# Gated recurrence: levels up to 16 and the diagonal scored in blocks of 32 keys, kept compact, spread out by ScalarE

## What was changed

Level 0 and the levels 1 to 16 never reach beyond a block of 32 tokens. Their scores are now computed by `near`: four matmuls for a head and tile, each of 32 keys against the 16 (level 0: 32) queries of the same 32 tokens, written to 32 rows of PSUM each. The masks shrink to 32 columns, and VectorE's masked copies go into a compact array `hg_near` (128 x 8 heads x 32 for a tile), which lies in the feed-forward stage's `gate` buffer and is cleared by GpSimd. ScalarE spreads it into `hg_sc` after level 16 (`place_near`, 8 copies) and also copies level 32 (`place_halves`, 8 copies), which VectorE did before; VectorE keeps level 64. `score(5)` moves into the middle of `unit(6, 0)`, and VectorE's split of the weights of slots 2 and 3 for the last units moves behind level 64.

```diff
--- before.py
+++ after.py
@@ -66,7 +66,9 @@
 
 CONSTS = ("ident", "ones", "cum", "neg_suffix", "neg_ones", "before", "before_add", "no_mask", "causal_add", "neg_spread")
 LEVELS = (0, 1, 2, 4, 8, 16, 32, 64)
-LEVEL_AT = (0,) + tuple(P + (P // 2) * n for n in range(len(LEVELS)))
+BLOCK = 32
+NARROW = LEVELS.index(BLOCK)
+LEVEL_AT = (0,) + tuple(BLOCK + (BLOCK // 2) * n for n in range(NARROW))
 HG_ORDER = (1, 0, 2, 3)
 VECTORS_AT = 5
 FOX_COL = (0, 2, 1, 3, 4, 5, 6, 7)
@@ -83,12 +85,14 @@
     }
     consts = np.concatenate([t[n] for n in CONSTS], axis=1).astype(np.float32)
     levels = []
-    for h in LEVELS:
+    i, j = i % BLOCK, j[:, :BLOCK]
+    for h in LEVELS[:NARROW]:
         if h:
             same = (i // (2 * h) == j // (2 * h)) & (i % (2 * h) < h) & (j % (2 * h) >= h)
-            levels.append(same[:, np.arange(P) % (2 * h) >= h])
+            levels.append(same[:, np.arange(BLOCK) % (2 * h) >= h])
         else:
             levels.append(i == j)
+    i, j = np.arange(P)[:, None], np.arange(P)[None, :]
     levels = np.concatenate(levels, axis=1).astype(np.float32)
 
     slopes = 2.0 ** (-8.0 * (np.arange(DA_H) + 1) / DA_H)
@@ -268,6 +272,7 @@
         hg_qrow, hg_o = (region(6144, TILES, D) for _ in range(2))
         hg_tot = region(6144, 2048)
         hg_f, hg_kT, hg_Q = region(8192, TILES, D), region(10240, TILES, D), region(12288, TILES, D)
+        hg_near = gate.rearrange("p t (h n) -> p t h n", h=HG_H)
         hg_sc = region(14336, TILES, HG_H, P)
         hg_sc_flat = region(14336, 2048)
         levels_raw = region(14336, LEVEL_AT[-1])
@@ -352,7 +357,7 @@
         post_half, post_sum = sem("post_half"), sem("post_sum")
         post_sq, post_std = sem("post_sq"), sem("post_std")
         hg_turned, hg_q, hg_sig, hg_k = sem("hg_turned"), sem("hg_q"), sem("hg_sig"), sem("hg_k")
-        hg_kT_ready, hg_qf = sem("hg_kT_ready"), sem("hg_qf")
+        hg_kT_ready, hg_qf, hg_placed = sem("hg_kT_ready"), sem("hg_qf"), sem("hg_placed")
         hg_totaled, hg_upd, hg_scored, hg_masked, hg_crossed, hg_copied = (sem(n) for n in (
             "hg_totaled", "hg_upd", "hg_scored", "hg_masked", "hg_crossed", "hg_copied"))
         hg_out, hg_squared, hg_mean, hg_std, hg_gate = (sem(n) for n in (
@@ -419,6 +424,15 @@
 
             return 1 + 2 * t if n == 1 else 4 + 2 * (n % 2) + t
 
+        def halves_of(n, t):
+
+            h = LEVELS[n]
+            for odd in range(2):
+                for block in range(P // 2 // h):
+                    at, rows = 2 * h * block, 2 * h * block + h * odd
+                    yield (hg_sc[at:at + h, t, odd:HG_H:2, at + h:at + 2 * h],
+                           ps[rows:rows + h, level_bank(n, t), 0:HG_H // 2 * h].rearrange("p (g n) -> p g n", g=HG_H // 2))
+
         def first_slot(st, c):
 
 
@@ -554,6 +568,8 @@
             nc.gpsimd.tensor_copy(levels, levels_raw).then_inc(levels_ready, 1)
             pool.wait_ge(levels_ready, 1)
             nc.gpsimd.memset(hg_sc_flat, 0.0).then_inc(levels_ready, 1)
+            pool.wait_ge(hidden_ready, 2 * NF)
+            nc.gpsimd.memset(gate[:, :, :], 0.0).then_inc(levels_ready, 1)
 
             pool.wait_ge(turned, 4 * (by_name["hg_out"].turned + 1))
             for n in range(ADA_UNITS):
@@ -838,6 +854,19 @@
                 def tile(r, t, h):
                     return r[:, t, h * P:(h + 1) * P]
 
+                def near(n, t, h):
+
+                    width = BLOCK // 2 if n else BLOCK
+                    for at in range(0, P, BLOCK):
+                        rows = slice(at, at + BLOCK)
+                        if n:
+                            queries = tile(hg_Q, t, h)[:, rows].rearrange("p (n two h) -> p n two h", two=2, h=LEVELS[n])[:, :, 1, :]
+                        else:
+                            queries = tile(hg_qT, t, h)[:, rows]
+                        last = nc.tensor.matmul(ps[rows, level_bank(n, t), h * width:(h + 1) * width], tile(hg_kT, t, h)[:, rows], queries,
+                                                start=True, stop=True, skip_group_check=True)
+                    return last
+
                 def narrow(n, t, h):
 
                     size = LEVELS[n]
@@ -863,16 +892,7 @@
                             pe.wait_ge(hg_upd, 4 * (n - 2) + 2 * (t + 1))
                             pe.wait_ge(hg_masked, 2 * (n - 2) + t + 1)
                         for h in range(HG_H):
-                            if n == 0:
-                                to = ps[:, 4 + 2 * t + h // 4, (h % 4) * P:(h % 4 + 1) * P]
-                                rhs = tile(hg_qT, t, h)
-                            elif LEVELS[n] >= 32:
-                                last = narrow(n, t, h)
-                                continue
-                            else:
-                                to = ps[:, level_bank(n, t), h * (P // 2):(h + 1) * (P // 2)]
-                                rhs = tile(hg_Q, t, h).rearrange("p (n two h) -> p n two h", two=2, h=LEVELS[n])[:, :, 1, :]
-                            last = nc.tensor.matmul(to, tile(hg_kT, t, h), rhs, start=True, stop=True)
+                            last = narrow(n, t, h) if n >= NARROW else near(n, t, h)
                         last.then_inc(hg_scored, 1)
 
                 def score_cross():
@@ -885,7 +905,8 @@
                     last.then_inc(hg_crossed, 1)
 
                 def weigh(t):
-                    pe.wait_ge(hg_masked, 2 * (len(LEVELS) - 1) + t + 1)
+                    pe.wait_ge(hg_masked, 2 * NARROW + t + 1)
+                    pe.wait_ge(hg_placed, 4)
                     if t:
                         pe.wait_ge(hg_copied, 1)
                     for h in range(HG_H):
@@ -921,8 +942,7 @@
                 score(3)
                 unit(5, 1)
                 score(4)
-                unit(6, 0)
-                score(5)
+                unit(6, 0, lambda: score(5))
                 score(6)
                 unit(6, 1, lambda: score(7))
                 score_cross()
@@ -1538,6 +1558,19 @@
                         act.wait_ge(split_used[2 * b + 1], st.filled[2 * b + 1] + st.chunks // 2)
                     nc.scalar.activation(hg_g[:, t, b * COLS:(b + 1) * COLS], acc(b, t), ACT.Silu).then_inc(hg_gate, 1)
 
+                def place_near(t):
+                    act.wait_ge(hg_masked, 2 * (NARROW - 1) + t + 1)
+                    for at in range(0, P, BLOCK):
+                        rows = slice(at, at + BLOCK)
+                        last = nc.scalar.copy(hg_sc[rows, t, :, rows], hg_near[rows, t, :, :])
+                    last.then_inc(hg_placed, 1)
+
+                def place_halves(t):
+                    act.wait_ge(hg_scored, 2 * NARROW + t + 1)
+                    for to, got in halves_of(NARROW, t):
+                        last = nc.scalar.copy(to, got)
+                    last.then_inc(hg_placed, 1)
+
                 nxt = following[id(st)]
                 weights(1)
                 keep(0)
@@ -1562,6 +1595,10 @@
                 keep(5)
                 weights(7)
                 gate(6, 0)
+                for t in range(TILES):
+                    place_near(t)
+                for t in range(TILES):
+                    place_halves(t)
                 gate(6, 1)
                 split_hi(0, nxt.filled[0])
                 split_hi(1, nxt.filled[1])
@@ -2151,28 +2188,24 @@
 
                 def masked(n):
                     h = LEVELS[n]
-                    m = levels[:, LEVEL_AT[n]:LEVEL_AT[n + 1]]
                     if n == 0:
-                        dve.wait_ge(levels_ready, 2)
+                        dve.wait_ge(levels_ready, 3)
                     for t in range(TILES):
+                        if n >= NARROW:
+                            for to, got in halves_of(n, t):
+                                last = nc.vector.tensor_copy(to, got)
+                            last.then_inc(hg_masked, 1)
+                            continue
+                        m = levels[:, LEVEL_AT[n]:LEVEL_AT[n + 1]]
                         if n == 0:
                             dve.wait_ge(hg_scored, t + 1)
-                            to, got = hg_sc[:, t, :, :], ps[:, 4 + 2 * t:6 + 2 * t, :].rearrange("p b (h n) -> p (b h) n", h=4)
-                            m_all = m.unsqueeze(1).to_broadcast([P, HG_H, P])
+                            to, got = hg_near[:, t, :, :], ps[:, level_bank(n, t), 0:HG_H * BLOCK].rearrange("p (g n) -> p g n", g=HG_H)
+                            m_all = m.unsqueeze(1).to_broadcast([P, HG_H, BLOCK])
                         else:
                             dve.wait_ge(hg_masked, 2 * (n - 1) + t + 1)
-                            to = hg_sc[:, t, :, :].rearrange("p g (n two h) -> p g n two h", two=2, h=h)[:, :, :, 1, :]
-                            got = ps[:, level_bank(n, t), :].rearrange("p (g n h) -> p g n h", g=HG_H, h=h)
-                            m_all = m.rearrange("p (n h) -> p n h", h=h).unsqueeze(1).to_broadcast([P, HG_H, P // (2 * h), h])
```

(16 more changed lines are left out.)

## The program it belongs to

```python
q, z_f, i, g = jnp.split(h @ w_in, 4, axis=-1)
f = lb + (1.0 - lb) * jax.nn.sigmoid(z_f)
log_f = jnp.log(jnp.maximum(f, MIN_GATE))
k = (1.0 - lb) * jax.nn.sigmoid(-z_f)
q = jax.nn.silu(q); v = i
def step(S, inp):                      # chunks of 64 tokens
    b = jnp.cumsum(lb_c, axis=2)
    o_inter = jnp.einsum('bhtk,bhkv->bhtv', qb * jnp.exp(b), S)
    diff = b[:, :, :, None, :] - b[:, :, None, :, :]
    decay = jnp.where(causal, jnp.exp(jnp.where(causal, diff, 0.0)), 0.0)
    scores = jnp.einsum('bhtk,bhtsk,bhsk->bhts', qb, decay, kb)
    o_intra = jnp.einsum('bhts,bhsv->bhtv', scores, vb)
    ...
o = rmsnorm(o, out_norm_g) * silu(g)
return o @ w_out
```

## The kernel as it stood

| | |
|---|---|
| time, median of 3 | 1600.05 us |
| the profiled execution: time, span | 1602.18 us, 1600.4 us |
| busy: PE, DVE, ACT | 99%, 71%, 51% |
| chain that ended last: PE, DVE, ACT | 95%, 3%, 2% |
| 251 to 325 us (scoring to the gate units), 74.00 us: PE, DVE, ACT busy | 72.59, 59.38, 21.72 us |
| granted PE clock there, DMA share | 1.00, 0.33 |

### One profiled run, no edit

One profiled execution on the slowest core, in us unless ns is written; L12 is line 12 of the kernel. 1 busy time (PEld: TensorE's weight loads), 2 busy tenths in 40 slices (PEclk: granted clock), 3 DMA queues, 4 the chain that ended last, 5 costly groups with the idle time before them and its releaser, 6 DMA issues.

```text
span 1600.4 us, 20855 instructions
## 1 busy us (share of the span) xinstructions
PE 1579.8 (99%) x7549; PEld 1305.9 (82%) x7549; DVE 1139.4 (71%) x1265; ACT 821.3 (51%) x992; POOL 66.7 (4%) x99
## 2 busy tenths in 40 slices
PE   7999999999999999999999999999999999999998
PEld 6888888888888888887888888888887888878887
DVE  5565668868777787777776878688787466775554
ACT  5455563354444544455666444554447566574443
POOL 2000100000000010000000000000000000000000
PEclk9999999999999999999999999999999999999999
DMA  7766753338888598854435988758884454447672
GB/s 248 247 195 216 238 188 113 121 132 273 274 271 270 174 307 262 282 196 171 145 129 173 297 273 271 262 182 286 274 302 153 144 171 144 165 153 217 208 217 86
DMA packets 242396, 337.25 MB, mean 211 GB/s; under 512 B 14185, under 2 KB 180290, under 8 KB 242336
## 3 DMA queue, kind: packets, MB, share of 16 engines
q1 hardware_dynamic: 196288, 281.05, 53.2%
q0 software_dynamic: 11280, 39.56, 6.8%
q10 hardware_dynamic: 34768, 15.83, 4.0%
HBM read 319.62 MB, written 1.05 MB: 200 GB/s over the span
## 4 chain that ended last, share of the span: by engine, by line
PE 95%; DVE 3%; ACT 2%; DMA 0%; issue 0%; SPq 0%; DVEq 0%; ACTq 0%
PE ps L574 28%; PE ps L576 27%; PE ps L575 27%; PE ps L626 4%; PE ps L634 2%; PE ps L875 1%; PE ps L583 1%; DVE w_lo L1870 1%; ACT w_hi L1328 1%; DMA raw<-ffn_w_in_dram 0%; PE ps L1145 0%; PE ps L1007 0%; PE ps L1033 0%; PE ps L808 0%; PE ps L1050 0%
## 5 line engine op out<-in xcount | busy, mean ns | idle before, releaser
L1870 DVE TENSOR_TENSOR w_lo<-raw,w_hi 128x2048 fp32r<-128x2048 f32 x265 | 604.0, 2289 | 199.6 <-ACT w_hi L1328 198.6
L1328 ACT CAST w_hi<-raw 128x2048 fp32r<-128x2048 f32 x265 | 503.9, 1911 | 324.4 <-PE ps L576 287.2
L574 PE MATMUL ps<-w_hi,actT_hi 128*128 128x512 f32 x1456 | 571.8, 393 | 1.2 <-ACT arena L1627 0.7
L576 PE MATMUL ps<-w_hi,actT_lo 128*128 128x512 f32 x1456 | 567.0, 389 | 0.0
L575 PE MATMUL ps<-w_lo,actT_hi 128*128 128x512 f32 x1456 | 566.7, 389 | 0.0
L574 PEld LDWEIGHTS ps<-w_hi,actT_hi 128*128 128x128 f32 x1456 | 273.4, 188 | 60.4 <-issue 3.3
L576 PEld LDWEIGHTS ps<-w_hi,actT_lo 128*128 128x128 f32 x1456 | 273.3, 188 | 57.3
L575 PEld LDWEIGHTS ps<-w_lo,actT_hi 128*128 128x128 f32 x1456 | 273.5, 188 | 55.4
L574 PE MATMUL ps<-w_hi,hT_hi 128*128 128x512 f32 x480 | 187.4, 390 | 0.0
L575 PE MATMUL ps<-w_lo,hT_hi 128*128 128x512 f32 x480 | 186.9, 389 | 0.0
L576 PE MATMUL ps<-w_hi,hT_lo 128*128 128x512 f32 x480 | 186.8, 389 | 0.0
(11 more groups left out here) (277 smaller groups left out, 1149.2 us busy)
## 6 DMA issues: line engine op xcount, KB each, us to landing
raw<-ffn_w_in_dram SPq DMA_DIRECT2D x174, 512.0 KB, 5.0
raw<-ffn_w_out_dram SPq DMA_DIRECT2D x88, 512.0 KB, 4.7
arena<-w_ada_dram POOLq DMA_DIRECT2D x72, 512.0 KB, 5.3
raw<-ffn_w_gate_dram SPq DMA_DIRECT2D x44, 512.0 KB, 4.1
raw<-ffn_w_up_dram SPq DMA_DIRECT2D x44, 512.0 KB, 5.0
raw<-ffn_w_down_dram SPq DMA_DIRECT2D x44, 512.0 KB, 4.4
raw<-w_in_dram SPq DMA_DIRECT2D x40, 512.0 KB, 4.6
raw<-hg_w_in_dram SPq DMA_DIRECT2D x32, 512.0 KB, 4.9
```

Of the source, the lines that this page charges most:

```text
L574: nc.tensor.matmul(to, hi, whi, start=start, stop=False, skip_group_check=True)
L576: return nc.tensor.matmul(to, lo, whi, start=False, stop=stop, skip_group_check=True)
L1328: nc.scalar.copy(w_hi[:, s, :], raw[:, s, :]).then_inc(hi_ready[s], 1)
L1870: nc.vector.tensor_tensor(w_lo[:, s, :], raw[:, s, :], w_hi[:, s, :].bitcast(F32), ALU.subtract)\
```

## A guess before measuring

TensorE was taken to set the pace where the change acts; -11 us on TensorE, -0.5 us of waits and +2 us for the late reduction gave -9.5 us, so 1590.5 us, between 1586.5 and 1595.0.

## Timing with the edit

The edit hardly moved the run time (-0.42%).

| | before | after |
|---|---|---|
| median, 6 runs each | 1600.69 us (1600.03 to 1601.91) | 1594.34 us (1592.83 to 1594.65) |
| ratio | | 0.9958, 95% interval 0.9947 to 0.9969 |
| span of the profiled execution | 1600.4 us | 1592.6 us |
| PE, DVE, ACT busy | 1579.8, 1139.4, 821.3 us | 1568.2, 1128.6, 826.8 us |

The change made the kernel 0.42% faster, about 6.4 us between the medians and 7.8 us between the two profiled spans.

The account below looks back on a forecast made before the run.

Parts of the forecast that it names:

- TensorE's own term: Scoring of levels 0 to 16: 192 matmul records replaced by 768 short ones, saving TensorE about 11 us, all on the path.
- the waits: VectorE's lighter update, score and mask chain keeps up, returning perhaps 1 us at level 32 and its like; summed as -0.5.
- the late reduction: VectorE's reduction after the values' product starts about 3 us late behind two weight splits, delaying output transposes: 1.5 to 2 us.
- TensorE bounds the stretch: In the changed stretch TensorE sets the pace, busy 72.59 of 74.00 us, with VectorE pieces only near levels 32 and 64.
- The pace of the short matmuls: 32-key records run four side by side at 12 ns as at level 32; 14 ns allowed, 10.8 us for 768.
- the work removed: Six levels' 192 matmul records, at 113 ns each, leave TensorE: 21.7 us.
- Nothing else in the term for TensorE: The new scoring's cost on TensorE was taken as 768 records at 14 ns, 10.8 us, with no other cost.
- The strongest rival: Short matmuls in a long run cost 36 ns each, 28 us for 768; time 1608 us; slower given 0.05.

## Looking back

### Why the prediction was right in its direction and 4 us too low

The main cause of the measured gain is that the four 32-key matmuls of a head run side by side because they write four different groups of 32 rows of PSUM. Levels 0 to 16 (level 0 is the diagonal) cost TensorE 21.15 us before (192 records) and 8.07 us of work after (768 records of about 10 ns; one matmul leaves two records). With the same 768 records ordered so that neighbours write the same rows, the work was 21.67 us and the kernel took 1604.47 us, 0.23% more than the one before (1601.47 us in the same session). Without the side-by-side running the change loses.

The Trainium skill, "TensorE: Matmul & The Clock Gate", Part 3, has this as column tiling: outputs in distinct groups of 32 PSUM partitions let matmuls run concurrently, with 2.38 times measured for three tiles. The runs agree, with 21.67 / 8.07 = 2.7 times for four (3.45 us against 1.30 us for one level).

What the profiled spans say of the sum, in TensorE's time from the first record of a stretch to the next product:

| | us |
|---|---|
| levels 0 to 16, records alone: 21.15 to 8.07 | -13.1 |
| gaps within them, 3.98 and 0.23 | +4.2 |
| product unit behind the long gap at half clock: 5.57 to 7.07 | +1.5 |
| level 32 and its wait for VectorE: 1.85 to 0.69 | -1.2 |
| wait for the normalised output: 0.32 to 1.24 | +0.9 |
| sum; the spans differ by -7.8 | -7.7 |

The forecast was -9.5 us. TensorE's own term came to -7.4 us (-13.1 + 4.2 + 1.5) against -11, the waits to -1.2 against -0.5, and the late reduction to +0.9 against +2. So three cautious sizes (2.1, 0.7 and 1.1 us) hid 3.9 of the 5.7 us that the hole and its slow clock cost; that the time came as close as it did is in part this luck. Of the 4 us between the forecast and the measured time 1.7 us lie in this sum; the medians differ by 1.4 us less than the two profiled spans, and the median of the kernel before was 0.6 us higher over six runs than over the three that the forecast started from.

- **TensorE bounds the stretch.** Right. With every masked copy made three times VectorE had 8.3 us more work, and the ratio to the kernel before was 0.9962 against 0.9958. VectorE's cheaper copies did not bring the gain.
- **The pace of the short matmuls, read as 12 ns from level 32's burst and allowed at 14.** Right in its mechanism and on the safe side in size: 10 ns. That made the new scoring 2.7 us cheaper than forecast; the work removed, read as 21.7 us, was 21.15 us, so the term without gaps came out 2.1 us better.
- **Nothing else in the term for TensorE: 768 records times a pace.** This is the step that failed, by 5.7 us. In the only run of 256 records (levels 0 and 1 back to back) TensorE stood for 3.98 us after the 199th, with "issue" as the reason, and the next product unit took 7.07 instead of 5.57 us at a granted clock of 0.54. The strongest rival did say that a long run can't keep the pace of a burst of 32, but as a cost of 36 ns on each record (1608 us); what came is one long hole at one place. With level 0 moved into the middle of the unit ahead, so that the same records come in two runs of 128, the hole and the slow clock were gone and the kernel took 1589.67 us, ratio 0.9929 against 0.9958.
- **About 0.5 us of recovered waits.** Right in kind, too small: TensorE's stretch at level 32 fell by 1.16 us, the 1.00 us wait for VectorE included.
- **1.5 to 2 us given back, because VectorE's reduction for the output's norm now comes late, behind weight splits.** Right in kind; it cost 0.9 us. The reduction started 2.7 us behind the values' product (302.61 to 305.27). That putting the splits back where they were would be faster on the whole was not tried.

What makes the hole is, by all that the traces show, that TensorE outruns the supply of its instructions. The supply itself is not seen, so this is concluded, from five findings:

- **No wait of the kernel stands there.** The hole comes 71 records into level 1, 7 behind the start of its second tile and between the two records of one matmul, while the kernel waits only ahead of a tile's first matmul. The same matmuls with the same waits have no hole when the run is cut in two.
- **It stands at one place in the program**, 57 records before the end of the run: in the kernel after, with the weight loads held back, with the slower order and with the masked copies made three times.
- **The weight loads do not make it, but lengthen it.** It was 2.34 us with none of them moving, and 3.98 us (3.52 us with the masked copies made three times) with 2 MB of them beside it.
- **The stops stand whole multiples of one distance apart.** In the kernel after, the 0.23 us stop in level 16 stands 634 records behind the hole, 5 times 127. With the loads held back, a 0.39 us stop in level 8 stands 507 records behind it, 4 times 127; with the run cut in two a 0.41 us stop stands before the same record. Counted in all TensorE instructions of the trace (weight loads, matmuls and those of its sequencer, which the views leave out) these distances are 1280 and 1023, so 5 and 4 times 256 to within one.
- **Transfers of the kind "instruction" fit.** Between 251 and 325 us the queue that moves them in pieces of 16 KB (q8) has 4 before and 9 after, and TensorE is the engine that got 576 records, each with its weight load, more to do. TensorE went on 1.3 to 1.5 us after the end of one: with the loads held back it ran from 251.90 to 253.34 and TensorE went on at 254.77, in the kernel after from 255.02 to 255.99 and 257.33, with the slower order from 254.42 to 255.39 and 256.90. With the run cut in two it ran from 250.66 to 251.82, ahead of level 1.

The stretch from the hole to the 0.23 us stop, in the kernel after (columns: length, busy time of PE, PEld, DVE, ACT, POOL with the number of instructions, granted PE clock, DMA share, GB/s):

```profile
253.50:284.65 31.15, 27.14 (x634) 22.05 (x634) 21.45 (x40) 8.24 (x5) 0.00 (x0) 0.95 0.38 134
```

It holds 634 matmul records and as many weight loads.

The Trainium skill, "Runtime: NRT & Kernel Launch", Instruction fetch mechanics, says that an engine's instructions come in blocks of 16 KiB, 256 instructions, and that crossing a block is mostly hidden. The transfers agree with the 16 KB, and the distances between the stops with the 256 instructions. That the crossing is hidden holds for most blocks here and not inside the run of 256, where the measured 3.98 us decide, nor for the stops of 0.23 to 0.41 us. As an estimate from that page's block and the trace's 10 ns for a matmul with its weight load: a block lasts 128 x 10 ns = 1.3 us in such a run, less than the 2.3 to 2.9 us that passed from the start of a transfer to the moment at which TensorE went on.

What stays open is how far ahead the fetch begins, why the stop in level 8 costs 0.4 us in two of the kernels and nothing in the kernel after, and whether the clock falls for the idle time alone or also for the run of short matmuls around it: every run here that had the one had the other.

### What to carry to other kernels

A matmul that uses only a 32-wide block of its output can be cut into 32-row pieces that run side by side, if neighbours in program order go to different groups of 32 PSUM rows; with the same pieces in the other order nothing is gained. Read the pace of short matmuls from a burst, but then ask how long the run is and put long work between short runs: here 128 records (1.3 us) between product units lost at most 0.4 us, and 256 back to back cost 4 us and a slow clock behind it. And copies in the shadow of TensorE are free to move to whichever engine idles, as long as what follows them on the old engine is not pushed late.

### What the runs showed of the hardware

- **Floor of a short fp32 matmul record.** Into the same rows one with 16 query columns costs 27 ns and one with 32 about the same, and four side by side come to 10 ns each. The Trainium skill, "TensorEngine Tiling (Array Packing)", Instruction Overhead, gives some 60 cycles below which a shorter free dimension saves nothing; at 2.4 GHz that is 25 ns, an estimate, and the 27 ns agree.
- **The floor follows the clock.** With every matmul writing the same rows as the one ahead, the 57 records behind the stop took 2.60 us at a granted clock of 0.50, 46 ns each, where they take 27 ns at 1.00.
- **A gap is paid twice.** After gaps of 1.68, 2.34 and 3.98 us the granted clock was at 0.50 no later than 1.3 us behind the restart, and the product unit behind them took 7.6, 7.3 and 7.1 us instead of 5.6. The shorter gap had no shorter echo. That the gap alone brings the clock down is not shown, as the short matmuls stood around it each time.
- **Stops of TensorE put down to "issue" can be told by their distance.** The short ones stood 634 and 507 matmul records behind the long one's place, 5 and 4 times 127.
